# Attention's output norm of three heads done one stage later, inside the next head's retention stage

**Profile.** The page is one execution under the profiler, slowest core; times in us unless marked ns, Lnnn a source line. Parts: engine busy times, 40 slices in busy tenths (PEclk is TensorE's granted clock), DMA queues, the critical chain, the costliest instruction groups (busy, mean ns, idle before and its releaser), DMA issues. The chain is left out here.

```text
span 6779.1 us, 109472 instructions
## 1 busy us (share of the span) xinstructions
PE 6259.9 (92%) x42814; PEld 5877.8 (87%) x42814; DVE 3591.1 (53%) x6659; ACT 2137.5 (32%) x3168; POOL 0.7 (0%) x6
## 2 busy tenths in 40 slices
PE   7998897979999989999979989879799999899999
PEld 6777777979999989999967777779799999899999
DVE  2444343337788865555424434433277888655554
ACT  2333333222234442222223333332222344422222
POOL 0000000000000000000000000000000000000000
PEclk8999998989999999999989999989899999999999
DMA  2222212223346655444322222122243466554443
GB/s 97 59 55 65 59 39 80 80 93 113 117 126 183 181 183 197 175 173 170 133 86 59 55 65 65 38 75 84 89 118 112 131 186 182 186 195 167 178 166 135
DMA packets 494295, 804.30 MB, mean 119 GB/s; under 512 B 81556, under 2 KB 302740, under 8 KB 475796
## 3 DMA queue, kind: packets, MB, share of 16 engines
q1 hardware_dynamic: 494020, 800.67, 37.0%
HBM read 616.20 MB, written 186.72 MB: 118 GB/s over the span
## 5 line engine op out<-in xcount | busy, mean ns | idle before, releaser
L1594 PE MATMUL ps<-xh,wh 128*128 128x288 f32 x4608 | 1376.1, 299 | 44.4 <-DVE wl L1810 44.4
L1594 PE MATMUL ps<-xl,wh 128*128 128x288 f32 x4608 | 1361.5, 295 | 0.0
L1594 PE MATMUL ps<-xh,wl 128*128 128x288 f32 x4608 | 1356.7, 294 | 0.0
L2010 PE MATMUL ps<-gh,vh 128*128 128x320 f32 (+1 forms) x4096 | 894.0, 300 | 76.9 <-DVE vl L2075 76.9
L1594 PEld LDWEIGHTS ps<-xh,wh 128*128 128x128 f32 x4608 | 866.8, 188 | 47.6 <-DVE wl L1810 45.3
L2010 PE MATMUL ps<-gl,vh 128*128 128x320 f32 (+1 forms) x4096 | 883.7, 297 | 0.0
L2010 PE MATMUL ps<-gh,vl 128*128 128x320 f32 (+1 forms) x4096 | 883.0, 297 | 0.0
L1594 PEld LDWEIGHTS ps<-xh,wl 128*128 128x128 f32 x4608 | 868.0, 188 | 0.0
L1594 PEld LDWEIGHTS ps<-xl,wh 128*128 128x128 f32 x4608 | 866.9, 188 | 0.0
L2075 DVE TENSOR_TENSOR vl<-vr,vh 128x512 fp32r<-128x512 f32 x512 | 353.5, 691 | 688.9 <-ACT vh L2030 688.9
L2010 PEld LDWEIGHTS ps<-gh,vh 128*128 128x128 f32 x4096 | 633.5, 191 | 89.7 <-issue 77.9
(11 more groups left out here) (361 smaller groups left out, 9160.9 us busy)
## 6 DMA issues: line engine op xcount, KB each, us to landing
raw<-in_u SPq DMA_DIRECT2D x256, 512.0 KB, 4.0
vr<-in_v SPq DMA_DIRECT2D x512, 256.0 KB, 2.8
activated<-go SPq DMA_DIRECT2D x256, 288.0 KB, 4.3
coefficients<-wt SPq DMA_DIRECT2D x36, 2048.0 KB, 9.3
gb<-activated SPq DMA_DIRECT2D x64, 1152.0 KB, 5.9
wb<-coefficients SPq DMA_DIRECT2D x64, 1152.0 KB, 8.4
wr<-in_w_cm SPq DMA_DIRECT2D x104, 512.0 KB, 4.4
wm<-in_w_merge SPq DMA_DIRECT2D x32, 768.0 KB, 4.2
```

Source lines behind the costliest of these rows:

```text
L1594: last = nc.tensor.matmul(out, wp[:, slot, k, :], xp[:, k, cols], start=(k == 0 and wp is T.wh and xp is T.xh), stop=(k == KD - 1 and wp i ...
L2010: last = nc.tensor.matmul(out, vp[:, x % 4, m * P:(m + 1) * P], gp[:, row, col:col + size], start=begins, stop=False, skip_group_check=True)
```

**Timings so far.**

| what | value |
|---|---|
| median of 3 runs | 6786.17 us (6776.58 to 6792.49) |
| the profiled execution, its own time | 6780.79 us |
| span of its trace | 6779.1 us |
| TensorE matmul (PE) busy | 6259.9 us, 92% |
| VectorE (DVE) busy | 3591.1 us, 53% |
| ScalarE (ACT) busy | 2137.5 us, 32% |
| mean granted TensorE clock | 0.956 |

**Computes.**

```python
def head_rms_norm(o, g):
    of = o.astype(jnp.float32)
    y = of * lax.rsqrt(jnp.mean(of * of, axis=-1, keepdims=True) + EPS)
    return y * g.astype(jnp.float32).reshape(N_HEADS, -1)
...
    o_diff = head_rms_norm(o, diff_norm) * (1.0 - lam_init)
    branches = jnp.stack([o_ret, o_hgrn, o_gdn, o_diff], axis=2)...
```

**Patch.** For heads 0, 1 and 2 the attention stage now ends with two ScalarE instructions: the square of the output and a plain copy of it, both from PSUM into a new SBUF tensor `late` of two rows. The next head's retention stage starts TensorE with the product with ones (into PSUM banks 2 and 3), ScalarE with Ln and Exp, and has VectorE's multiply behind the masked scores. TensorE's state products, which write banks 2 and 3, wait for the Ln to have read them. Head 3 keeps its norm in the attention stage.

```diff
--- before.py
+++ after.py
@@ -444,12 +444,12 @@
     sp.dma_start(T.s_in[:], state[l, :, h].rearrange("s k v -> k s v")).then_inc(s["s_loaded"], 16)
 
 
-def retention_stage(nc, T, l, h, slot):
+def retention_stage(nc, T, l, h, slot, late_slot):
 
     q, k, g = T.ret
     hq, hf, hg, hneg = T.hgrn
     qd = T.wk[:, 2, :]
-    with stage(nc, *W_SEMS, *AHEAD, "small_in", "scored", "turned", "sc_ready", *FINISH, *STATES) as (block, s):
+    with stage(nc, *W_SEMS, *AHEAD, "small_in", "late_sum", "late_mean", "late_root", "scored", "turned", "sc_ready", *FINISH, *STATES) as (block, s):
         s["w"] = [s["w0"], s["w1"], s["w2"], s["w3"]]
 
         @block.sync
@@ -463,6 +463,8 @@
 
         @block.tensor
         def _(pe):
+            if late_slot is not None:
+                wide_product(nc, T, 2, lambda k: T.ones, lambda k: T.late_sq, 1).then_inc(s["late_sum"], 1)
             for t in range(TILES):
                 last = nc.tensor.matmul(tile(bank(T, 4, NP_), t), tile(k, t), tile(q, t), start=True, stop=True)
             last.then_inc(s["scored"], 1)
@@ -470,6 +472,8 @@
                 last = nc.tensor.transpose(tile(bank(T, 6, NP_), t), tile(k, t), T.ident)
             last.then_inc(s["turned"], 1)
             pe_ahead(nc, pe, T, s, HGRN_SLOTS, 0, 1)
+            if late_slot is not None:
+                pe.wait_ge(s["late_mean"], 1)
             pe_state_products(nc, pe, T, s, lambda t: T.vt[:, t, 0:P])
             pe_ahead(nc, pe, T, s, HGRN_SLOTS, 1, 1)
             pe.wait_ge(s["sc_ready"], 1)
@@ -492,6 +496,11 @@
                 else:
                     act_take(nc, act, T, s, u, b, hg, ACT.Silu)
 
+            if late_slot is not None:
+                act.wait_ge(s["late_sum"], 1)
+                nc.scalar.activation(T.rs, halves(T, 2), ACT.Ln, bias=T.eps, scale=1.0 / P).then_inc(s["late_mean"], 1)
+                act.wait_ge(s["late_mean"], 1)
+                nc.scalar.activation(T.rs, T.rs, ACT.Exp, scale=-0.5).then_inc(s["late_root"], 1)
             take(0)
             take(1)
             act_square(nc, act, T, s)
@@ -510,6 +519,11 @@
                                     ALU.mult).then_inc(s["keys_ready"], 1)
             link(nc.vector.tensor_tensor(qd, q, T.hc[:, H_QD:H_QD + NP_], ALU.mult))
             nc.vector.tensor_tensor(T.sc, bank(T, 4, NP_), T.hc[:, H_RM:H_RM + NP_], ALU.mult).then_inc(s["sc_ready"], 1)
+            if late_slot is not None:
+                dve.wait_ge(s["late_root"], 1)
+                link(nc.vector.scalar_tensor_tensor(out=two(T.br[:, late_slot, :].rearrange("p a n -> p (a n)")),
+                                                    in0=two(T.late), scalar=T.cols[:, 8:9], in1=T.rs,
+                                                    op0=ALU.mult, op1=ALU.mult))
             dve_prompt_states(nc, dve, T, s, link, T.hc[:, H_GT:H_GT + TILES])
             dve_sample_states(nc, dve, T, s, link, T.hc[:, H_G8:H_G8 + DEC_B])
             dve.wait_ge(s["small_in"], 16)
@@ -1231,7 +1245,8 @@
                                             at[:, i * NS + b * DEC_T:i * NS + (b + 1) * DEC_T], start=False,
                                             stop=(b == DEC_B - 1 and i == PAGES - 1))
             last.then_inc(s["o_ready"], 1)
-            pe_finish(nc, pe, T, s)
+            if not more:
+                pe_finish(nc, pe, T, s)
 
         @block.scalar
         def _(act):
@@ -1289,8 +1304,14 @@
             nc.scalar.copy(at[:, 0:PAGES * NS], bank(T, 2)[:, 0:PAGES * NS]).then_inc(s["s_at"], 1)
             nc.scalar.copy(at[0:NS, PAGES * NS:(PAGES + 1) * NS],
                            bank(T, 2)[0:NS, PAGES * NS:(PAGES + 1) * NS]).then_inc(s["s_at"], 1)
-            act_square(nc, act, T, s)
-            act_root(nc, act, T, s)
+            if more:
+                act.wait_ge(s["o_ready"], 1)
+                nc.scalar.activation(T.late_sq, bank(T, 4, N), ACT.Square)
+                nc.scalar.copy(T.late, bank(T, 4, N)).then_inc(s["o_squared"], 1)
+                act.wait_ge(s["o_squared"], 1)
+            else:
+                act_square(nc, act, T, s)
+                act_root(nc, act, T, s)
 
         @block.vector
         def _(dve):
@@ -1351,12 +1372,13 @@
             nc.vector.tensor_scalar(diag[0][0][:, 0:NS], dc[:, C_STK:C_STK + NS], sm(0, 0), None, ALU.mult
                                     ).then_inc(s["diag_ready"], 1)
             link(nc.vector.tensor_tensor(gain, T.ph[:, Q_DN:Q_DN + 1], T.pl[:, L_OL:L_OL + 1], ALU.mult))
-            dve_finish(nc, dve, T, s, link, gain, slot, None)
+            if not more:
+                dve_finish(nc, dve, T, s, link, gain, slot, None)
 
 
 def head(nc, T, l, h, more):
 
-    retention_stage(nc, T, l, h, br_slot(0, h))
+    retention_stage(nc, T, l, h, br_slot(0, h), br_slot(3, h - 1) if h else None)
     hgrn_stage(nc, T, l, h, br_slot(1, h))
     gdn_stage(nc, T, l, h, br_slot(2, h), more)
     attention_stage(nc, T, l, h, br_slot(3, h), more)
@@ -2166,6 +2188,8 @@
                     T.ph = sb(sub, "ph", [P, PH_W])
                     T.vt = sb(sub, "vt", [P, TILES, 3 * P])
                     T.st = sb(sub, "st", [P, 5, P])
+                    late = sb(sub, "late", [P, 2, N])
+                    T.late, T.late_sq = late[:, 0, :], late[:, 1, :]
                     T.s_in = sb(sub, "s_in", [P, DEC_B, P])
                     T.s_new = sb(sub, "s_new", [P, DEC_B, P])
                     T.kt = sb(sub, "kt", [P, TILES, P])
```

**Effect.** New time over old: 0.998, so close to no change.

The changed kernel took 6779.38 us as the median of 12 runs (6768.55 to 6784.82), the kernel before 6789.42 us in the same comparison (12 runs, 6776.58 to 6803.47). The ratio is 0.998 with a 95% interval of 0.9972 to 0.9988. By the medians the change gives 10.0 us, less than half of the 24 us that were forecast; the interval of the ratio allows 8 to 19 us.

A forecast was written before the change was run, and what follows sets the result against it. The prediction held the norm's serial chain at each boundary, and TensorE's gapless work in retention, to be on the path. Six boundaries at 5.3 - 1.1 = 4.2 us give 25 us (worse case 18); taking 24 gave 6762 us, range 6747 to 6777.

The forecast's parts named there:

- The norm's tail leaves the path: End of attention stage: norm chain with barrier shrinks to square and copy, ending at about 349.5; 5.3 us saved per boundary.
- The product with ones, first in the retention stage, costs 1.1 us: Retention stage start: TensorE's four matmuls are fully on the path, 1.1 us if the clock's rise stays, 2.3 if it moves.
- Ln, Exp and VectorE's multiply are off the path there: Retention stage: Ln and Exp need about 4.0 us, state products begin 7.9 us in; the 0.82 us multiply fits VectorE's wait.
- Each boundary gives 4.2 us, so six give 25: Six attention-to-retention boundaries: 5.3 less 1.1 us each gives 25 us, or 3.0 each and 18 us in the worse case.
- The way to a slower kernel: Retention stage: clock at 0.50 until about 371 us adds some 9 us per boundary, about 6810 us; slower had chance 0.03.

**Why the prediction was wrong.**

The forecast was 6762 us, 24 us below before, and 6779.38 came, about 10 us below. Its terms one by one:

- **The norm's tail leaves the path: 5.3 us at each of six boundaries.** Right, a little small. At the first boundary the time from the square to the next stage's first matmul fell from 7.73 to 2.12 us, 5.6 us, as square and copy overlap slightly and end 1.18 us after the square's start instead of 1.30. The six boundaries together gave 33.5 us in the traces. The six attention stages got only 26.5 us shorter, as their part ahead of the square, which the change leaves alone, took 7.0 us longer, with 41.3 us at 1.2 GHz instead of 23.4.
- **The product with ones, first in the retention stage, costs 1.1 us.** Right as its own price. It takes 2.26 us at 1.2 GHz, but the clock's rise did not wait for the added work (in the mean of the six boundaries it came 4.2 us after the stage's first matmul before the change and 4.6 after it), and the six retention stages grew by 6.7 us in all.
- **Ln, Exp and VectorE's multiply are off the path there.** Right, though Ln and Exp needed 5.0 us from the stage's first matmul and not 4.0, as Ln waited for the product: the multiply ended at 358.59, the state products came at 359.22.
- **Each boundary gives 4.2 us, so six give 25.** This is the step that failed, in going from the boundaries to the whole kernel. The boundaries did give 33.5 - 6.7 = 26.8 us in the traces, but the sum took all other work to keep its time, and put nothing for a change of the clock there. That work has the same instructions, but its granted clock was not the same, and it took 28.3 us longer in the traces.
- **The way to a slower kernel: the clock stays at 1.2 GHz deep into the retention stage.** It did not, it rose 2.9 to 5.9 us after the first matmul. The price of 9 us for it was also too high: a clock at 1.2 GHz until 371 us instead of 360.6 costs TensorE half of 10.4 us, which with the product's 1.1 makes 6.3 us a boundary and a time of about 6792 us, not 6810. The clock was the right suspect in the wrong stages.

The main cause of the small gain is TensorE's clock in stages away from the boundaries, HGRN2 above all. In each HGRN2 stage TensorE pauses 2.65 us for VectorE (3.0 in head 3), and around the end of that pause the clock can fall to 1.2 GHz for 6.8 to 10.2 us, at about 3.4 us a time for the shorter drop. It fell in 8 of 8 HGRN2 stages after the change and in 5 of 8 before it, in the two profiled executions: 479.3 against 466.3 us. The number that shows it is that of a pair of kernels, with and without the change, in which 2.1 us of matmuls without use fill that pause and HGRN2 never drops: there the same move is worth 30.5 us (6765.03 to 6734.51), without them 10.0 (6789.42 to 6779.38). The ranges that the runs allow, 21 to 41 us and 8 to 19, do not touch, so some of the saving is lost by way of the clock in HGRN2. How much is known only roughly. The medians say 20 us. The traces say 13.0 for HGRN2, and in the pair with the filled pause other stages favoured the changed kernel: the boundaries and the product make up 23.0 of its 43.9 us between the traced executions.

The product's shift of the following work is one way into it. With the product alone added to the kernel before, the time rose by 20.2 us (14 to 26), where six times 1.1 us are its own price, and all eight HGRN2 stages dropped. But it is not the only way: with the product taken out of the changed kernel the time stayed (6778.19 us), 5.7 us given back in the retention stages and a lower mean clock (0.9533 against 0.9541). In the traces it is where the pause falls that orders the drops of heads 1 to 3: all four stages whose pause ended 65.6 to 66.18 us after the clock's last rise kept 2.4 GHz, and all twenty on either side of that dropped. A shift of 1.1 us is enough to leave that place. No run moved the pause alone, so this is argued and not shown.

The Trainium skill, page "TensorE: Matmul & The Clock Gate", section "What's actually happening", says that the activity monitor runs freely, so that the number of matmuls that the same kernel makes at the slow clock varies with its phase from run to run. The runs agree in so far as their mean clock varies: the 23 runs of the kernel before spread over 30.5 us (6779.07 to 6809.61), at mean clocks from 0.956 for the fastest to 0.952 for the slowest. The same page, in the section "Why this matters for your kernels", advises against idle gaps of TensorE between bursts of matmuls, as they bring the clock down in mid-kernel, but only against gaps longer than this one. The measurement decides here: in the traces before and after the change, pauses of 2.65 us went with a drop in 9 of 12 stages, and with the pause filled, and 0.75 us left of it, none of 16 HGRN2 stages dropped (12 of them with pauses of 0.75 us, 4 with 1.1).

What stays open is how the loss divides. HGRN2 accounts for 13.0 of the 28.3 us in the pair of traces. The part of attention ahead of the square was 7.0 us longer after the change than before, and in the pair with the filled pause 6.6 us shorter. The end of head 3's gated DeltaNet stage and head 3's attention stage, where TensorE works in short bursts and no projections for a next head fill in, were 9.0 and 3.5 us longer after than before, and in the pair with the filled pause 4.7 and 6.9 us shorter after than before. The traces show that this is again time at 1.2 GHz, not whether it follows from the change or is chance. Why the clock spares the one place in HGRN2, and what places the drops of the other stages, was not settled.

**What to carry to other kernels.**

A saving at a stage's boundary is safe only as far as the other stages keep their clock: look there for pauses of TensorE around which the clock sometimes falls, and compare the granted clock stage by stage before adding up. Where such a pause recurs, filling it with matmuls of no use can pay: here about 2.1 us of them per HGRN2 stage brought 27 us in the kernel before, and only with them did moving the norm give at least the 24 us forecast. Where the clock's drops scatter from run to run, one traced pair is not the result: this one showed +1 us where the medians showed -10.

**What the runs showed of the hardware that was not expected.**

- Added matmuls made the kernel faster: eight more instructions a stage, 64 in all, and 27.3 us less (6792.32 to 6765.03), with the mean granted clock of the runs at 0.9580 against 0.9543.
- The clock can fall after TensorE has resumed work behind the pause of 2.65 us in HGRN2. In head 1's stage of the first layer after the change it fell 1.9 us after: the first 8 matmuls took 1.13 us as at full clock, the 16 from 425.80 on 6.48 us. Over the four kernels whose pause was not filled 26 of the 28 drops began 0.2 to 2.1 us after work had resumed, and two began 0.4 and 0.5 us before.
- Taking 1.1 us of TensorE's work from six stages of the changed kernel made no difference that 12 runs can tell (6779.38 to 6778.19), and adding as much to the kernel before cost 20.2 us. In a kernel with pauses of this kind the price of a small shift is not its length.
